# Two folds and one multiplication of the conditioning move between the first tiles of a macaron trunk step

### What does this kernel compute?

```python
mod = jax.nn.silu(c) @ w_ada + b_ada
sh1, sc1, g1, sh2, sc2, g2, sh3, sc3, g3 = jnp.split(mod, N_MOD, axis=-1)
h = _rmsnorm(x, norm_ffn1) * (1 + sc1) + sh1
x = x + 0.5 * g1 * _swiglu(h, w1_gate, w1_up, w1_down)
# ... mixer (conv module and mLSTM), then a second FFN of the same form
```

### What was edited?

TensorE does only the first two batches with their folds, and the multiplication of the third, before the FFN. The third batch's fold goes behind tile 0 of the pair, the fourth batch's multiplication behind tile 1 and its fold behind tile 2. ScalarE's copies of batches three and four go before tiles 2 and 4, instead of 1 and 3. Work and instruction counts are the same.

```diff
@@ TensorE, ffn(p, ada_too); a key is (unit, feature tile), 1 for the pair
-                at = {(1, 5): (modulate,), (2, 1): (fold_up,), (2, 2): (modulate,), (2, 6): (fold_up,), (2, 7): (modulate,),
+                at = {(1, 0): (fold_up,), (1, 1): (modulate,), (1, 2): (fold_up,), (1, 5): (modulate,), (2, 1): (fold_up,), (2, 2): (modulate,), (2, 6): (fold_up,), (2, 7): (modulate,),
                       (3, 3): (fold_up,), (3, 4): (modulate,), (3, 7): (fold_up,)} if ada_too else {}
@@ TensorE, opening
             pe.wait_ge(fold_ready, 1)
-            for n in range(EARLY_ADA):
+            for n in range(2):
                 modulate()
                 fold_up()
+            modulate()
             ffn(0, True)
@@ ScalarE
             def early_copies(k):
-                for _ in range({0: 2, 1: 1, 3: 1, 7: 1}.get(k, 0)):
+                for _ in range({0: 2, 2: 1, 4: 1, 7: 1}.get(k, 0)):
                     ada_copy()
```

### Where does the old version spend its time?

How to read it: one execution, slowest core, us unless ns; L and a number is a source line. 1 busy time by engine, 2 the same in 40 slices (tenths; PEclk the granted TensorE clock), 3 DMA queues, 4 the chain that set the end, 5 groups by cost and what they waited for, 6 DMA issues and landing times.

```text
span 3041.4 us, 42533 instructions
## 1 busy us (share of the span) xinstructions
PE 2906.8 (96%) x17487; PEld 2820.1 (93%) x17487; DVE 1512.5 (50%) x2513; ACT 631.9 (21%) x824; POOL 153.2 (5%) x259
## 2 busy tenths in 40 slices
PE   5899999999987999999999999999899999999995
PEld 4799999999987998998998998999799999999995
DVE  6133333333357865854954945753443333333336
ACT  3111111111123122222222133331121111111112
POOL 0000000000000703003003000000000000000000
PEclk8999999999998999999999999999999999999998
DMA  6312122111112122212212214223101111111111
GB/s 236 138 70 69 69 69 74 70 69 69 69 43 78 58 54 66 96 47 80 82 47 82 87 65 140 86 94 123 42 29 48 41 48 41 41 48 41 41 48 59
DMA packets 83119, 217.39 MB, mean 71 GB/s; under 512 B 28352, under 2 KB 28480, under 8 KB 82496
## 3 DMA queue, kind: packets, MB, share of 16 engines
q1 hardware_dynamic: 83000, 215.86, 20.7%
q10 hardware_dynamic: 8, 0.00, 0.0%
HBM read 184.03 MB, written 31.81 MB: 71 GB/s over the span
## 4 chain that ended last, share of the span: by engine, by line
PE 91%; DVE 5%; DVEq 2%; issue 1%; ACT 0%; DMA 0%; SPq 0%; ACTq 0%
PE slots L676 84%; PE bank_x L928 1%; DVE work L1352 1%; DVE work L1361 1%; PE bank_x L769 1%; PE bank_x L902 1%; DVEq L1376 1%; PE slots L789 1%; DVE w_lo L1314 1%; PE bank_x L892 0%; PE bank_y L905 0%; DVEq L1405 0%; PE bank_y L882 0%; PE bank_y L780 0%; PE bank_y L929 0%
## 5 line engine op out<-in xcount | busy, mean ns | idle before, releaser
L676 PE MATMUL slots<-u_hi,w_hi 128*128 128x364 f32 (+1 forms) x4032 | 919.0, 336 | 25.6 <-DVE u_lo L1385 14.1
L676 PE MATMUL slots<-u_lo,w_hi 128*128 128x364 f32 (+1 forms) x4032 | 893.9, 330 | 0.0
L676 PE MATMUL slots<-u_hi,w_lo 128*128 128x364 f32 (+1 forms) x4032 | 891.2, 330 | 0.0
L676 PEld LDWEIGHTS slots<-u_hi,w_hi 128*128 128x128 f32 x4032 | 696.4, 190 | 56.8 <-issue 49.8
L676 PEld LDWEIGHTS slots<-u_hi,w_lo 128*128 128x128 f32 x4032 | 704.2, 189 | 0.0
L676 PEld LDWEIGHTS slots<-u_lo,w_hi 128*128 128x128 f32 x4032 | 703.0, 189 | 0.0
L1314 DVE TENSOR_TENSOR w_lo<-w_raw,w_hi 128x1024 fp32r<-128x1024 f32 x220 | 269.6, 1226 | 445.5 <-ACT w_hi L1020 445.1
L1020 ACT ACTIVATE w_hi<-w_raw 128x1024 fp32r<-128x1024 f32 x220 | 232.0, 1055 | 756.5 <-PE slots L676 746.2
L1319 DVE SCALAR_TENSOR_TENSOR y<-glu,w_dw,y 128x1024 f32<-128x1024 f32 x240 | 302.2, 1300 | 10.4 <-issue 0.9
L1319 DVE SCALAR_TENSOR_TENSOR x<-slots,m_g,x 128x728 f32<-128x728 f32 x368 | 257.7, 742 | 0.2 <-issue 0.2
L1417 DVE TENSOR_TENSOR work<-work,slots 128x1092 f32<-128x1092 f32 x44 | 56.9, 1292 | 399.9 <-PE slots L676 399.6
(11 more groups left out here) (253 smaller groups left out, 1740.9 us busy)
## 6 DMA issues: line engine op xcount, KB each, us to landing
w_raw<-w_units_dram SPq DMA_DIRECT2D x220, 512.0 KB, 3.5
ada<-ada_units_dram SPq DMA_DIRECT2D x64, 512.0 KB, 6.1
st<-state_dram SPq DMA_DIRECT2D x32, 257.0 KB, 4.7
C_s_out<-st SPq DMA_DIRECT2D x32, 257.0 KB, 5.3
x_keep<-x SPq DMA_DIRECT2D x1, 4368.0 KB, 12.7
ga_keep<-th SPq DMA_DIRECT2D x8, 546.0 KB, 5.9
gb_keep<-th SPq DMA_DIRECT2D x8, 546.0 KB, 6.5
th<-gb_keep SPq DMA_DIRECT2D x8, 546.0 KB, 4.8
```

What stands on the lines that cost most here:

```text
L676: last = pe.matmul(slots[:, s, g, 0:b - a], w_of(w), r[:, k, a:b], start=(k == 0 and q == 0), stop=(k == K - 1 and q == 2))
```

### How fast was the old version?

| what | value |
|---|---|
| profiled execution | 3043.16 us, span 3041.4 us |
| granted TensorE clock, mean | 0.98 |
| TensorE (PE) busy | 2906.8 us, 96% |
| VectorE (DVE) busy | 1512.5 us, 50% |
| ScalarE (ACT) busy | 631.9 us, 21% |
| chain that ended last | PE 91%, DVE 5% |
| PE busy in the first two of 40 slices | 0.5, 0.8 |

### What was expected?

The prediction took TensorE in the opening to be bound by what releases it, not its own work. Earlier start less moved pieces less slow running, 9.5 - 3.5 - 0.5 = 5.5 us, gave 3038.2 us, range 3035.3 to 3041.2.

### Faster or slower?

About level: a run takes 0.16% less time than it did.

The kernel after has a median of 3037.9 us over 12 runs (3034.49 to 3041.53), against 3043.09 us for the kernel before over 12 runs beside it (3040.54 to 3045.78). The ratio is 0.9984, with a 95% interval of 0.9976 to 0.9991: 5.2 us faster, with an interval of about 2.7 to 7.3 us.

A forecast was written before the change was run, and what follows sets the result against it.

The forecast's parts named there:

- The pair's start: Opening, TensorE: the pair starts at about 41.7 us, when its first input tile is complete, some 9.5 us sooner.
- The price of the moved pieces: Between the pair's tiles: two folds and a multiplication at the full clock cost TensorE 0.8 + 1.9 + 0.8 = 3.5 us.
- The slow clock at the pair's start: Pair's first matmuls: up to 5.5 us of slow running against 3.8 before, losing another 0 to 0.9 us.
- VectorE and the later work: After the pair's start: VectorE keeps pace, fourth fold ends at about 56.5, fifth multiplication and all behind come 5.5 us sooner.
- The way to the other side: Opening: fourth fold some 6 us late, TensorE stalls and cools, about 3046 us; slower by over 0.2% had chance 0.04.

### Why was the prediction right?

**What was foretold and what came.** The forecast was 3038.2 us, between 3035.3 and 3041.2, a gain of 5.5 us or 0.18%, most likely within 0.2%. Measured were 3037.9 us and 5.2 us (0.17%, interval 0.09 to 0.24%). Taken from the three-run median of before, as the forecast did, 5.5 us give 3043.61 - 5.5 = 3038.1 and not 3038.2, a slip of no weight. An interval of 2.7 to 7.3 us cannot confirm a sum to 0.3 us, so a hit this close owes something to luck; what bears the mechanism out is the trace, term by term.

**The pair's start.** Foretold: the pair of units, freed from the fourth conditioning batch, starts as soon as VectorE has its first tile, some 9.5 us sooner. Measured, from the end of VectorE's reciprocal (the last event ahead of anything that was changed): 8.51 us instead of 17.93, so 9.42 us. TensorE's wait there ends on VectorE's last piece of the first tile (u_lo), as foretold.

**The price of the moved pieces.** Foretold: two folds and a multiplication between the pair's tiles cost 0.8 + 1.9 + 0.8 = 3.5 us at the full clock. From the start of each to the start of the next group (a row's own length overlaps the next row) the trace has 0.81 (48.45 to 49.26), 1.85 (52.42 to 54.27) and 0.81 (57.36 to 58.17), together 3.47.

**The slow clock at the pair's start.** Foretold: the pair's first matmuls lose 0 to 0.9 us more to the slow clock than before, taken as 0.5. The pair's first tile took 5.55 us (42.90 to 48.45) against 4.87 before (51.16 to 56.03), so 0.68, inside the foretold bounds. The bound of 5.5 us of slow running was an allowance with no row behind it. The size is that of two single executions: with TensorE's order of before and only ScalarE's copies moved, the same tile took 5.59 us. The granted clock was 0.50 (1.2 GHz) from 36.9 to 48.4 us; TensorE had stood idle for 2.36 us just before the pair. The Trainium skill, page "TensorE: Matmul & The Clock Gate", Part 1, puts it as "the default state is throttled, and activity releases the throttle". The trace agrees: with small extra matmuls in the waits ahead of the pair the granted clock was 1.00 there, and the first tile took 3.06 us (42.69 to 45.75); that kernel had a median of 3036.29 us.

**The sum.** The three terms give 9.42 - 3.47 - 0.68 = 5.3 us, and the fifth batch's multiplication, for which ScalarE waits ahead of its last tile, came 4.92 us sooner (32.90 us behind the reciprocal instead of 37.82). The remaining 0.35 us is a term that the forecast did not have. It lies at the edges of the moved pieces: the first group of matmuls behind each takes 0.58 to 0.61 us to the next start, and the one just ahead of the multiplication 0.60, where the others take 0.50.

**VectorE and the later work.** Foretold: VectorE keeps its pace, and the fourth batch's fold ends just as VectorE asks for it. The fold ended about 0.6 us later than that and VectorE stood for 0.67 us; this reached nothing, since TensorE took its next tiles without a wait. ScalarE's copy ahead of its last tile waited for the fifth multiplication in both kernels (12.71 us before, 7.03 after), so the gain passed through it: 4.9 us in the trace of the opening and 5.2 us in the medians.

**The way to the other side** (the fourth fold so late that TensorE starves, about 3046 us) did not come. What did give such a time was the loss of the early start: with TensorE held back until three tiles were complete, and the new order otherwise whole, the kernel took 3046.33 us, 8.4 us above the change.

**The main cause, stated outright.** The kernel is 5.2 us faster because TensorE no longer works through the fourth batch's fold, and the wait ahead of it, before it starts the pair. Moving that one fold alone (behind the third tile, with its copy) gave 3037.8 us, the whole gain of the change. In its trace this saved the wait of 2.2 us, the fold's 1.7 us at the slow clock, and 1.65 us of slow running in the pair's first tile, and cost 0.8 us. How far the 1.65 us repeat from execution to execution is not shown. Moving the third batch's fold and the fourth batch's multiplication as well starts the pair 5.4 us sooner still (8.51 instead of 13.91). It pays that back: 0.8 + 1.85 us for the pieces, and 2.3 us because the pair's first tile now runs slow (5.55 against 3.22 us) in place of the fold and the multiplication that had run slow before. The fifth multiplication then comes 32.90 us behind the reciprocal instead of 33.04, and the medians are 3037.9 and 3037.8 us. Neither of these two moves was run by itself, so that they break even is read from this comparison. This last step the forecast did not see: it took the change as one piece and never asked which part earns.

**What did not bring it.** ScalarE's new order of copies alone gave 3044.01 us, not below before (ratio 1.0004, 0.9995 to 1.0013). Running the moved pieces at the full clock was not enough by itself either: they did so in the kernel with the held-back pair (0.95 us a fold, 1.92 the multiplication), which was not faster than before.

### What carries over to other kernels?

To price an earlier start, take the rows between the old start and the moment the input is ready, subtract what now runs inside, and add the granted clock's cost: the first work behind a wait may run at half rate. Count that cost on whichever work bears it: here it was 2.7 us on a fold and a multiplication ahead of the pair (5.38 us instead of 2.65), or 2.3 us on the pair's own first tile, nearly the same. Split a change of several moves into its parts, because one may earn everything and the others break even. For an effect of a few us in 3 ms, take enough runs for the medians and in the traces count from the last unchanged event ahead of the change, not by the spans of two traces.

### What did the runs show of the hardware?

Waits of equal length in equal code had different consequences. Behind a wait of 3.00 us for a weight tile, the profiled execution of the change ran its matmuls slow from 100.36 to about 106 us (1.11 us for three), and the kernel before ran them at full rate from the start (0.66 us). With only ScalarE's copies moved, the matmuls behind the same wait began at full rate and then ran slow while TensorE was busy: the granted clock was 0.51 from 106.3 to 109.6 us. Such stretches are a likely source of the spread of 5 to 8 us between executions of one kernel: of the 12 executions of the change the fastest (3034.49 us) had a mean granted clock of 0.983, and the one profiled (3041.32) 0.979. The Trainium skill, page "TensorE: Matmul & The Clock Gate", Part 1, says that the number of slow matmuls at a start varies from run to run of one kernel. These traces are of different kernels, but with TensorE's order unchanged they agree: the slow stretch at the pair's start lasted 3.8 us in the kernel before (51.16 to 54.93) and 5.6 us (52.6 to 58.2, clock 0.50) with only the copies moved.

TensorE can also be busy and stay slow: with the fourth fold alone moved, it was busy without a gap from 42.5 to 47.8 us at a granted clock of 0.50, on small and narrow matmuls, and came to the full rate just behind them. The dense stream of 364-column matmuls in the change was slow for as long, 42.9 to 48.4 us, so the small size of the pieces is not shown to be the reason. The rows with the fourth fold alone moved:

```profile
core 0: us, PE busy (x) PEld busy (x) DVE busy (x) ACT busy (x) POOL busy (x), PEclk, DMA share, GB/s
42.50:47.80 5.30, 5.30 (x24) 2.37 (x24) 4.53 (x9) 1.30 (x2) 0.00 (x0) 0.50 0.02 5
47.90:51.10 3.20, 3.20 (x22) 3.20 (x19) 2.88 (x9) 1.78 (x3) 0.00 (x0) 0.95 0.61 193
```
